# Four modulation chunks moved to layer 1's norm, and the first stage reordered, in a two-layer diffusion trunk

### What is the reference?

```python
s_lat, s_ctx = jax.nn.silu(c), jax.nn.silu(c_ctx)[None, :]
h, hc = x, ctx                                   # 512 latent and 256 context tokens, D = 1024
for layer in range(2):
    m  = jnp.split((s_lat @ ada_w[layer] + ada_b[layer])[:, None, :], 6, axis=-1)   # ada_w: 1024 x 6144
    mc = jnp.split((s_ctx @ ada_w[layer] + ada_b[layer])[:, None, :], 6, axis=-1)
    u  = rms_norm(h, norm1_g[layer]) * (1 + m[1]) + m[0]
    ...                                          # uc the same, of hc and mc
    y, yc = attn_mixer(...) if layer % 2 == 0 else gla_mixer(...)
    h = h + m[2] * y
    u = rms_norm(h, norm2_g[layer]) * (1 + m[4]) + m[3]
    h = h + m[5] * expert_choice_ffn(u, ...)     # 16 experts, top-k tokens each
    ...                                          # layer 0 does the same for hc
return h
```

### What was edited?

Two things change. First, attention now carries only chunks 0 to 3 of layer 1; chunks 4 and 5 are formed while layer 0's experts are chosen, and chunks 6 to 9 in phase 6, behind layer 0's last expert, while scatter and readback are under way. Their loads come ahead of those of `gla_w_in`, and all loads of `gla_w_in` now wait for the readback. ScalarE sums the squares of the first three tiles between the copies of chunks 8 and 9. Second, in phase 0 the load of `H` is issued directly after the first chunk's, the wait for the constants ahead of chunk 1 is gone, the loads of `attn_w_in` wait for chunk 3, ScalarE takes the squares after chunk 0 and not after chunk 3, and the inverse roots and the scaled rows `xhat` are made in phase 0, ahead of VectorE's part of the modulation.

```diff
@@ plan of the ring
-        plan += [(("ada", l, c), 5 if l == 0 or c % 2 == 0 else 1) for l in range(2) for c in range(12) if (0, 3) < (l, c) < (1, 8)]
+        plan += [(("ada", l, c), 5 if l == 0 or c % 2 == 0 else 1) for l in range(2) for c in range(12) if (0, 3) < (l, c) < (1, 4)]
...
-        plan += [(("ada", 1, 8 + h), s) for h, s in enumerate((2, 5))]
+        plan += [(("ada", 1, 4 + h), s) for h, s in enumerate((2, 5))]
         plan += [(("moe", 0, e, s), s) for e in range(E) for s in range(SLOTS)]
-        plan += [(("gla", c), 3 + c % 3) for c in range(6)]
+        plan += [(("ada", 1, 6 + h), h) for h in range(4)]
+        plan += [(("gla", c), 3 + (c + 1) % 3) for c in range(6)]
@@ where the chunks are formed
-        for what, l, i in ada_steps(1, range(4)):
+        for what, l, i in ada_steps(1, range(2)):
...
-        ada_at |= {("route", 0, i): [x] for i, x in enumerate(ada_steps(1, (4,)))}
+        ada_at |= {("route", 0, i): [x] for i, x in enumerate(ada_steps(1, (2,)))}
+        ada_at |= {("readback", i): [x] for i, x in enumerate(ada_steps(1, (3, 4)))}
@@ SyncE, loads
             load_ada(0, 0)
-            sp.wait_ge(consts_loaded, ACT_CONSTS)
-            load_ada(0, 1)
-            for c in range(2, 4):
-                load_ada(0, c)
             sp.dma_start(H[:, 0:LT, :], A["x"][0].rearrange("(t p) d -> p t d", p=P)).then_inc(h_loaded, 16)
             sp.dma_start(H[:, LT:TT, :], A["ctx"][0].rearrange("(t p) d -> p t d", p=P)).then_inc(h_loaded, 16)
+            for c in range(1, 4):
+                load_ada(0, c)
+            sp.wait_ge(slot_full[place[("ada", 0, 3)][0]], 16)
...
-            for c in range(1, 7):
+            for c in range(1, 4):
                 load_ada(1, c)
...
-            load_ada(1, 7)
-
...
-                                  2: lambda: [load_ada(1, c) for c in (8, 9)]}.get(s, lambda: None)) for s in (0, 1, 3, 4, 2, 5)])
+                                  2: lambda: [load_ada(1, c) for c in (4, 5)]}.get(s, lambda: None)) for s in (0, 1, 3, 4, 2, 5)])
             w = A["gla_w_in"][0].rearrange("(p k) n -> p k n", p=P)
+            for c in range(6, 10):
+                load_ada(1, c)
+            sp.wait_ge(moe[0].readback0, 16)
+            sp.wait_ge(moe[0].readback1, 16)
             for c in range(6):
                 load(("gla", c), w[:, :, c * BW:(c + 1) * BW])
-                if c == 0:
-                    sp.wait_ge(moe[0].readback0, 16)
-                    sp.wait_ge(moe[0].readback1, 16)
@@ TensorE and VectorE, phase 6
             experts(0)
+            for i in range(6):
+                ada(("readback", i))
@@ VectorE
-            def norm(l, w, tiles):
+            def statistics(l, w, tiles):
                 s = norm_s[(l, w)]
                 dve.wait_ge(s.sumsq, s.n.sumsq + tiles)
                 dve_after(v.tensor_scalar(MSR[:, 0:tiles], STAT[:, 304:304 + tiles], 1.0 / D, EPS, ALU.mult, ALU.add))
                 v.reciprocal(STAT[:, 8:8 + tiles], MSR[:, 0:tiles]).then_inc(s.inverse, 1)
                 dve.wait_ge(s.rstd, s.n.rstd + 1)
+
+            def norm(l, w, tiles):
+                s = norm_s[(l, w)]
+                if (l, w) != (0, 0):
+                    statistics(l, w, tiles)
                 for t in range(tiles + 1):
-                    if t < tiles:
+                    if t < tiles and (l, w) != (0, 0):
                         v.tensor_scalar(xhat[:, t, :], H[:, t, :], MSR[:, t:t + 1], None, ALU.mult).then_inc(s.xhat, 1)
@@ VectorE, phase 0
             dve.wait_ge(consts_loaded, ACT_CONSTS)
+            statistics(0, 0, TT)
+            for t in range(TT):
+                v.tensor_scalar(xhat[:, t, :], H[:, t, :], MSR[:, t:t + 1], None, ALU.mult).then_inc(norm_s[(0, 0)].xhat, 1)
             for i in range(6):
                 ada((0, i))
@@ ScalarE, phase 0 (roots is the inverse's square root, taken out of norm)
             for i in range(6):
                 ada((0, i))
-                if i == 3:
+                if i == 0:
                     act.wait_ge(h_loaded, 32)
                     for t in range(TT):
                         act_after(a(sq_junk, H[:, t, :], ACT.Square, accum_out=STAT[:, 304 + t:305 + t]))
                         act.drain().then_inc(norm_s[(0, 0)].sumsq, 1)
+                    roots(norm_s[(0, 0)], TT)
@@ ScalarE, phase 6
             experts(0)
-            squares(1, 0, TT, moe[0])
+            for i in (0, 1, 3):
+                ada(("readback", i))
+            squares(1, 0, range(TT // 2), moe[0])
+            ada(("readback", 4))
+            squares(1, 0, range(TT // 2, TT), moe[0])
```

More of the change, by code:

```diff
@@ L1602, in squares @@
             def squares(l, w, tiles, updated):
-                for t in range(tiles):
+                for t in tiles:
                     if w == 0:
@@ L1610, in squares, with roots @@
                     act.drain().then_inc(norm_s[(l, w)].sumsq, 1)
+            def roots(s, tiles):
+                act.wait_ge(s.inverse, s.n.inverse + 1)
+                a(MSR[:, 0:tiles], STAT[:, 8:8 + tiles], ACT.Sqrt).then_inc(s.rstd, 1)
             def norm(l, w, tiles):
                 s = norm_s[(l, w)]
-                act.wait_ge(s.inverse, s.n.inverse + 1)
-                a(MSR[:, 0:tiles], STAT[:, 8:8 + tiles], ACT.Sqrt).then_inc(s.rstd, 1)
+                if (l, w) != (0, 0):
+                    roots(s, tiles)
                 for u in range(tiles):
@@ L1851, in _ @@
             a(by_slice(MROW[:, 0, :]), bank(4, 2).rearrange("p (k x) -> p k x", k=KD), ACT.Copy).then_inc(outp[0].gate_act, 1)
-            squares(0, 1, TT, outp[0])
+            squares(0, 1, range(TT), outp[0])
             end(act, "act")
@@ L1984, in _ @@
             a(by_slice(MROW[:, 0, :]), bank(4, 2).rearrange("p (k x) -> p k x", k=KD), ACT.Copy).then_inc(outp[1].gate_act, 1)
-            squares(1, 1, LT, outp[1])
+            squares(1, 1, range(LT), outp[1])
             end(act, "act")
```

### Where does the old version spend its time?

The page is one execution under the profiler, slowest core; times in us unless marked ns, Lnnn a source line. Parts: engine busy times, 40 slices in busy tenths (PEclk is TensorE's granted clock), DMA queues, the critical chain, the costliest instruction groups (busy, mean ns, idle before and its releaser), DMA issues. The chain is left out here.

```text
span 2324.6 us, 24540 instructions
## 1 busy us (share of the span) xinstructions
PE 1999.7 (86%) x8712; PEld 1085.6 (47%) x8712; DVE 1054.7 (45%) x1702; ACT 871.0 (37%) x1433; POOL 229.8 (10%) x236
## 2 busy tenths in 40 slices
PE   3999989989869999999994999967887887777776
PEld 1444456454546767667663444434543322222222
DVE  0532146661479999999994114045425110011101
ACT  2212145561258888888884226112122100000000
POOL 2000010000001222132220000010000000000000
PEclk8999999999989999999997999988998899999999
DMA  9233402432459999999976111000026899999997
GB/s 329 57 109 128 144 1 73 144 115 104 181 216 342 380 369 378 380 370 382 373 270 225 60 37 37 0 0 0 1 109 260 325 399 412 405 405 404 407 412 294
DMA packets 79504, 525.15 MB, mean 226 GB/s; under 512 B 7025, under 2 KB 8080, under 8 KB 54864
## 3 DMA queue, kind: packets, MB, share of 16 engines
q1 hardware_dynamic: 66976, 486.55, 53.5%
q0 software_dynamic: 10960, 36.86, 5.9%
q10 hardware_dynamic: 1504, 0.87, 0.1%
HBM read 503.29 MB, written 20.99 MB: 226 GB/s over the span
## 5 line engine op out<-in xcount | busy, mean ns | idle before, releaser
L1252 DVE TENSOR_TENSOR WSPLIT<-RING,WSPLIT 128x1024 fp32r<-128x1024 f32 x384 | 448.4, 1217 | 37.1 <-ACT WSPLIT L1668 35.8
L1668 ACT ACTIVATE WSPLIT<-RING 128x1024 fp32r<-128x1024 f32 x384 | 399.2, 1061 | 97.6 <-PE PS L699 87.9
L699 PE MATMUL PS<-WSPLIT,XSPLIT 128*96 128x512 f32 x1536 | 368.0, 397 | 7.6 <-issue 4.4
L749 PE MATMUL PS<-RING,XR 128*64 128x512 f32 x1024 | 252.0, 645 | 80.1 <-DMA RING<-in_moe_w_up 39.0
L699 PEld LDWEIGHTS PS<-WSPLIT,XSPLIT 128*96 128x96 f32 x1536 | 247.0, 163 | 116.0 <-DVE WSPLIT L1252 9.7
L836 PE MATMUL PS<-RING,UT 128*128 128x512 f32 (+1 forms) x480 | 191.2, 552 | 3.7 <-issue 1.9
L749 PEld LDWEIGHTS PS<-RING,XR 128*64 128x64 f32 x1024 | 74.2, 147 | 246.8 <-issue 131.0
L699 PE MATMUL PS<-WSPLIT,HSPLIT 128*96 128x512 f32 x768 | 185.2, 397 | 4.3 <-DVE WSPLIT L1252 4.3
L1305 DVE TENSOR_TENSOR XR<-XR,PS 128x512 f32<-128x512 f32 x16 | 11.0, 688 | 318.8 <-PE PS L749 318.8
L699 PEld LDWEIGHTS PS<-WSPLIT,HSPLIT 128*96 128x96 f32 x768 | 123.8, 163 | 62.8 <-DVE WSPLIT L1252 7.0
L1012 PE MATMUL PS<-RING,UT 128*128 128x512 f32 x320 | 140.2, 596 | 1.2 <-issue 0.8
(11 more groups left out here) (245 smaller groups left out, 2286.1 us busy)
## 6 DMA issues: line engine op xcount, KB each, us to landing
RING<-in_moe_w_gate SPq DMA_DIRECT2D x64, 2048.0 KB, 12.7
RING<-in_moe_w_up SPq DMA_DIRECT2D x64, 2048.0 KB, 13.5
RING<-in_moe_w_down SPq DMA_DIRECT2D x64, 2048.0 KB, 10.4
RING<-in_ada_w SPq DMA_DIRECT2D x24, 2048.0 KB, 9.8
RING<-in_gla_w_in SPq DMA_DIRECT2D x6, 2048.0 KB, 8.3
RING<-in_attn_w_in SPq DMA_DIRECT2D x4, 2048.0 KB, 13.8
xhat<-XR POOLq DMA_DIRECT2D x10, 512.0 KB, 16.5
RING<-in_gla_w_out SPq DMA_DIRECT2D x2, 2048.0 KB, 10.7
```

Of the source, the lines that this page charges most:

```text
L699: last = mm(bank(out + nn)[0:NPAD, :], X[:, x_part, kk, :], w[:, w_part, nn * BW:(nn + 1) * BW], start=(kk == 0 and x_part + w_part == 0), ...
L749: last = mm(o.rearrange("p (x k) -> p x k", k=4), X, w.rearrange("p (x k) -> p x k", k=KD)[:, :, 4 * nn:4 * nn + 4], start=(kk == 0), stop ...
L1252: v.tensor_tensor(w[:, 1], RING[:, sl, k * D:(k + 1) * D], w[:, 0].bitcast(F32), ALU.subtract).then_inc(slot_free[sl] if k == 3 else s.low, 1)
L1668: a(WSPLIT[:, buffer_of(e, i), 0], RING[:, sl, k * D:(k + 1) * D], ACT.Copy).then_inc(s.high, 1)
```

### How fast was the old version?

| what | value |
|---|---|
| device time, median of 3 | 2330.85 us (2330.33 to 2332.74) |
| profiled execution | 2326.78 us, its span 2324.6 us |
| granted TensorE clock, mean of the span | 0.952 |
| TensorE matmul busy | 1999.7 us (86%) |
| VectorE, ScalarE busy | 1054.7 us (45%), 871.0 us (37%) |
| memory traffic | 525.15 MB, mean 226 GB/s |
| first matmul of the input projection starts | 69.55 us |
| last scatter of layer 0's experts issued | 1252.73 us |
| readback of `H` issued, first square on it starts | 1258.19 us, 1265.39 us |
| squares end, first matmul of layer 1's mixer starts | 1272.9 us, 1289.10 us |
| modulation matmuls beside attention | 317.8 to 498.8 us, 128 of them |

### Faster or slower?

The edit hardly moved the run time (-0.38%).

The changed kernel takes 2322.23 us, the median of 5 runs (2320.62 to 2323.91), against 2330.85 us for the kernel before (2328.78 to 2333.78 in 5 runs). The ratio is 0.9962 with a 95% interval of 0.9947 to 0.9976: faster by 8.6 us, and between 5.6 and 12.4 us by the interval.

A forecast was written before the change was run, and what follows sets the result against it. Stages sit between phase barriers, so each gain or loss passes to the end; in attention TensorE is fullest but not the only limit. Terms -7.5 - 7 + 2 = -12.5 us gave 2318.5 us, 2309 to 2327 us in 8 of 10 cases.

The forecast's parts named there:

- Attention: Attention stage: eighteen pieces of chunks leave it, each costing about 0.42 us with the rest hidden in softmax waits; 7.5 us saved.
- four steps: Attention: four steps with a piece took 16.85 us, the same kinds without 15.18 us, giving about 0.42 us a piece.
- First stage: First stage and the norm behind it: stage ends near 51.5 against 53.6 us, norm some 2 us shorter; 7 us saved.
- a case on the other side: Loads delay constants to 26 us, scatter and readback by 8 us, half clock in attention: 2336 us; slower given 0.04.
- Layer 1's norm: Gap at layer 1's norm: two vectors of two chunks take some 22 us, squares end 2 us later, loads included.

### Why was the prediction right in sign and size, and where its terms were wrong?

The forecast was 12.5 us faster, 2318.5 us, and 8.6 us were measured (2322.23 us, inside 2309 to 2327 us). That it came as near as this is in part luck, since the errors of the terms partly cancel. In one pair of traces attention brought 2.3 us more than forecast and the first stage 6.4 us less, layer 1's norm cost 1.5 us more, and 1.0 us went where nothing was forecast.

**Main cause.** The kernel is faster because four modulation chunks left attention, which fell from 217.05 to 207.28 us. With this move alone the kernel took 2321.63 us beside 2329.99 us, ratio 0.9962, the same ratio as the whole change. With the new order of the first stage alone it took 2330.61 us, ratio 1.0003. Attention took 207.2 to 207.5 us in all five traces with the move and 217.05 and 217.50 us in the two without it.

**Attention: forecast 7.5 us, measured 9.8 us.** The mechanism was right: the pieces of chunks, about 1.05 us each, partly filled waits for the softmax chain. The size came from four steps, taken as typical, with 1.67 us saved. They weren't: the steps repeat in a cycle of six, and the four held both steps that save little, the one that ends in the wait for VectorE (4.20 us with its piece, 4.24 us without) and the one behind it (4.12 and 4.56 us). Each of the two steps left out saves nearly a whole piece (2.97 and 2.03 us, 4.09 and 3.11 us). A whole cycle went from 23.96 to 20.36 us, 3.6 us for six pieces or 0.60 us each, and eighteen pieces make 10.8 us; 9.8 us were seen over the stage, and the 1.0 us between them isn't accounted for. TensorE spent about 6.3 us of a cycle on pieces (the starts of the instructions behind them, summed over a cycle). Of the 2.7 us not gained, 0.98 us are a longer wait for VectorE (1.04 us, then 2.02 us), and 1.7 us the clock: behind the 2.02 us wait three groups took 1.22, 1.08 and 1.80 us, where the same groups had 0.72, 0.60 and 1.09 us at the full clock. The granted clock was 0.64 in the 4.7 us behind the wait and 1.00 in the rest of the cycle, so TensorE passed part of these 4.7 us at the lower of its two levels, 1.2 GHz. Over the last 72 us of attention it was 0.91; before the change it was 0.98 there, and 1.00 while there were pieces. That the longer wait brings the drop fits all of these cycles, but no run changed the wait alone. The Trainium skill, "TensorE: Matmul & The Clock Gate", section "What's actually happening", says that the low clock is the default and activity lifts it; the trace agrees, as the clock was at 0.64 behind the wait and back at 1.00 some 4.7 us later, with TensorE busy throughout.

**First stage: forecast 7 us, measured 0.6 us.** This is the step that failed. The forecast put the small vectors that gate the first modulation chunk, chunk 0, at 20 us; they came at 26.0 us, where they had been at 16.4 us, and all that follows chunk 0 moved with them. Chunk 2 started at 46.0 us and not near 40 us: the 20 us from the vectors to chunk 2 were forecast rightly, and only their start was wrong. The stage's end came at 58.9 us and not at 51.5 us, 6.0 us of that by the vectors, and this used up what the norm behind it gained (from the stage's end to the projection 10.0 us, where it had been 15.9 us). The forecast did count the 3 MB of `H` as in flight beside the vectors, since their loads moved from 21 us to 1.5 us, and named a delay to 26 us as a case on the other side. But it priced them at 3.6 us where they cost 9.7 us. With the wait for the vectors put back ahead of `H` they came at 16.7 us, the projection started at 63.4 us, 5.5 us earlier than in the changed kernel, and the kernel took 2314.79 us, ratio to before 0.9935 (0.9914 to 0.9956). With the wait behind `H`, so that no later chunk was in flight, they came at 25.4 us and the ratio stayed at 0.9962. So it is `H` and not the chunks behind it. The large constant table (808 KB) isn't what was late: it landed 9.1 us after its issue before and 9.7 us in the changed kernel, the 24 KB bias vector behind it on ScalarE's queue 11.9 and 21.2 us. A bias vector of the same size and layout, issued at 7.9 us on GpSimd's queue, landed 6.5 and 6.7 us after its issue. So the loads of `H` held back the vectors on ScalarE's queue and not every small load; a kernel that issues the gating vectors on GpSimd's queue wasn't run. The Trainium skill, "DMA: Bandwidth & Descriptors", section "Queues, rings and completion order", says that a DMA engine takes turns between queues packet by packet; that would let many small packets on one queue wait for a large one of another at each turn. The late vectors on ScalarE's queue fit this and the quick one on GpSimd's queue isn't explained by it alone; no run here tells it from another order of service.

**Layer 1's norm: forecast 2 us given back, measured 3.5 us.** TensorE, idle for 25.7 us there, did take the chunks without setting the end: its wait for the first rows was still 5.85 us. The two vectors of two chunks took 24.0 us (1241.1 us to 1265.0 us) where 22 us were forecast, since chunk 8 took 5.33 and not 3.63 us, at a granted clock of 0.68. What was undersized is the cost of their loads to the last scatter: 8.07 us from its issue to the readback's, where it had been 5.46 us. With the loads cut to an eighth it was 5.68 us, but the stretch from the scatter to the mixer gained only 1.7 us, as the copy of chunk 8 on ScalarE then held back the first square. The rest is 0.6 us for a copy between the squares and 0.3 us in the readback, which is within what traces differ by there (6.8 to 7.5 us).

**What wasn't counted:** 0.7 us between attention and the experts of layer 0 and 0.3 us in the experts. Between attention and the experts it was 139.7 us before and 140.3 to 140.7 us in all six other traces, among them 140.4 us with the new order of the first stage alone. With the move alone it was 140.7 us. So neither part of the change is needed for it, and the one trace of the kernel before may have been short there; the cause stays open. The 0.3 us in the experts are within the scatter.

The whole sum by stage is 0.6 + 9.8 - 0.7 - 0.3 - 3.5 = 5.9 us up to the mixer of layer 1 in one pair of traces, at the low end of the interval of 5.6 to 12.4 us from the timed runs.

### What carries over to other kernels?

Take the cost of work laid beside a loop from a whole period of the loop: four steps of six gave 0.42 us for a piece, the period 0.60 us. Before a large load is moved to the start, look at which small loads gate the first instruction: here 3 MB beside them cost 9.7 us of waiting and used up 5.5 us of the 6.2 us by which the projection starts earlier once one wait in the load queue keeps them apart. Moving work into an engine's idle gap moves its loads there too; here 8 MB beside the last scatter on the critical path made it 2.6 us longer, of the 9.8 us won elsewhere, and with these loads cut to an eighth 1.7 us came back.

### What did the runs show of the hardware that was not expected?

A wait of only 2.02 us in an otherwise full loop was followed by matmuls at the lower clock, in each of the later cycles of attention (granted clock 0.64 in the 4.7 us behind the wait at 457.3 us, and 0.91 over 441 to 513 us). This cost nearly twice what the longer wait itself did, 1.7 us against 0.98 us. And a 24 KB vector whose load was issued at 2.7 us on ScalarE's queue landed at about 24 us while 5 MB on SyncE's queue were in flight, but at about 14.6 us beside 2 MB. An 808 KB table issued earlier on the same queue was hardly touched (9.1 and 9.7 us), and neither was a vector of the same size and layout on GpSimd's queue (6.5 us beside the 2 MB and 7.1 us beside the 5 MB).
